# Decoder trunk on eight cores: both norms transposed by transposing transfers instead of by TensorE, and the first group reordered

### Which function is being tuned?

```python
def rmsnorm(x, g):
    xf = x.astype(jnp.float32)
    y = xf * lax.rsqrt(jnp.mean(xf * xf, axis=-1, keepdims=True) + EPS)
    return (y * g.astype(jnp.float32)).astype(x.dtype)

def mixer_block(h, hist_b, hist_c, spatial_fn, w_in, ...):
    z = h @ w_in                                   # 1024 -> 2304
    za_u, za_v, zb_a, zb_g, zc_b, zc_c, zc_x = jnp.split(z, ...)
    ya = jax.nn.gelu(za_u) * spatial_fn(layernorm(jax.nn.gelu(za_v), ...), ws_tril, a_bias)
    xb = jnp.concatenate([hist_b, zb_a * jax.nn.sigmoid(zb_g)], axis=1)
    yb = jax.nn.silu(layernorm(causal_dwconv(xb, b_conv_w) + b_conv_b, ...))   # width 31
    xc = jnp.concatenate([hist_c, zc_c * zc_x], axis=1)
    yc = zc_b * causal_dwconv(xc, c_conv_w)                                    # width 3
    return jnp.concatenate([ya, yb, yc], axis=-1) @ w_out, ...

for l in range(DEPTH):                             # DEPTH = 2, D = 1024
    x = x + mixer_block(rmsnorm(x, norm1_g[l]), ...)
    h = rmsnorm(x, norm2_g[l])
    x = x + jnp.square(jax.nn.relu(h @ w_ff1[l])) @ w_ff2[l]        # 1024 -> 4096 -> 1024
y = rmsnorm(x, norm_f_g)
```

### What does the change do?

Norm 1: SP transposes each tile of `xn` straight into `hT`. Norm 2: SP stores `xn` untransposed to `hd`, and the load of `h2T` transposes tile by tile. TensorE's transposes (`norm_t`, `n1`, `n2`), ScalarE's copies (`n1v`, `n2v`), the bf16 identity and the two tiles that shared memory (`uv`) go. In the first group the two setups and some taps stand in the steps A3 and A4, and SP's loads of the next rows, of the second norm's weights and of `gfb` come after some blocks of `w_in`. In the first block of a piece the units of the first half of its tiles come first. Taps per unit, three slot weights and the order of `glu` and `ystat` change as well.

```diff
-WEIGHT = [2, 2, 2, 2, 2, 2, 2, 2, 2, 2, 2, 2, 4, 4, 3, 2]
+WEIGHT = [2, 2, 2, 2, 2, 2, 2, 2, 2, 2, 2, 2, 5, 3, 3, 2]
...
-def unit1(k, i):
+def unit1(k, b, i):
     ng = len(groups1(k))
-    uh, j = i // (4 * ng), i // 4 % ng
+    if b == 0:
+        j, uh = i // 8, i // 4 % 2
+    else:
+        uh, j = i // (4 * ng), i // 4 % ng
     return uh, j, uh * 4 + i % 4
+def first_use(k, b, i):
+    return i in [min(x for x in range(n1u(k)) if unit1(k, b, x)[0] == uh) for uh in range(2)]
+def last_use(k, b, i):
+    return i in [max(x for x in range(n1u(k)) if unit1(k, b, x)[0] == uh) for uh in range(2)]
+def squares_for(k, b, t):
+    j = 0 if t < groups1(k)[0][1] else 1
+    return max(x for x in range(n1u(k)) if unit1(k, b, x)[1] == j) + 1
...
-    hd = [nc.dram_tensor("hd%d" % i, [17, 128, D], BF16).ap() for i in range(L)]
+    hd = [nc.dram_tensor("hd%d" % i, [T, D], BF16).ap() for i in range(L)]
...
 # SP
             def store_h(m):
-                t0, n = tile0(m), nt(m)
-                sp.wait_ge(S.a_nv, NC(qn2(m) + 1))
-                sp.dma_start(out=hd[ly(m)][t0:t0 + n].rearrange("t p f -> p t f"),
-                             in_=h2s[:, 0:n, :, :].rearrange("p t c n -> p t (c n)")).then_inc(S.hds, 16)
+                t0, n, q = tile0(m), nt(m), qn2(m)
+                sp.wait_ge(S.d_xn, NC(q + 1))
+                sp.dma_start(out=hd[ly(m)][t0 * 128:(t0 + n) * 128, :].rearrange("(t p) d -> p t d", p=128), in_=xn[:, 0:n, :]
+                             ).then_inc(S.hds, 16)
             def load_h2(k, j):
...
-                sp.dma_start(out=h2T[:, t0:t0 + n, :, :].rearrange("p t c n -> p t (c n)"),
-                             in_=hd[FLY[k]][FT0[k] + t0:FT0[k] + t0 + n].rearrange("t p f -> p t f")).then_inc(S.h2l[j], 16)
+                for t in range(t0, t0 + n):
+                    r = (FT0[k] + t) * 128
+                    sp.dma_start_transpose(out=h2T[:, t, :, :], in_=hd[FLY[k]][r:r + 128, :]).then_inc(S.h2l[j], 16)
+            def transpose_n1(m):
+                if m > 0:
+                    sp.wait_ge(S.p_b, m)
+                for tt in range(nt(m)):
+                    sp.wait_ge(S.d_xn, NC(qn1(m)) + tt + 1)
+                    sp.dma_start_transpose(out=hT[:, :, tt * 128:(tt + 1) * 128], in_=xn[:, tt, :]).then_inc(S.htl, 16)
...
             for l in range(L):
-                if l == 1:
-                    load_x(1)
-                    load_gb(0, 1)
...
-            sp.dma_start(out=gfb[:], in_=norm_f_g.unsqueeze(0).partition_broadcast(128)).then_inc(S.gfl, 16)
+            transpose_n1(0)
+            sp.wait_ge(S.win[3], 32)
+            load_x(1)
+            sp.wait_ge(S.win[6], 32)
+            load_gb(0, 1)
...
-                for pos in ("A9", "B", "N1", "A1", "A2"):
+                units(units_at(m, "A9"))
+                if m + 1 < NM:
+                    transpose_n1(m + 1)
+                for pos in ("B", "N1", "A1", "A2"):
                     units(units_at(m, pos))
...
 # TensorE
             def a1(m):
                 pe.wait_ge(S.win[0], 32 * (ly(m) + 1))
-                pe.wait_ge(S.a_nv, NC(qn1(m) + 1))
+                pe.wait_ge(S.htl, 16 * TI(m + 1))
...
-            def norm_t(q, banks):
-                for tt in range(NSEQ[q]):
-                    pe.wait_ge(S.d_xn, NC(q) + tt + 1)
-                    for c in range(8):
-                        ins = pe.transpose(psb[banks[tt]][:, c * 128:(c + 1) * 128], xn[:, tt, c * 128:(c + 1) * 128], ident_bf[:])
-                    ins.then_inc(S.p_nt, 1)
...
             for m in range(NM):
+                if m == 0:
+                    setup(0)
                 a3(m)
                 units(units_at(m, "A3"))
                 a4(m)
+                if m == 0:
+                    setup(1)
                 units(units_at(m, "A4"))
-                if m > 0:
-                    n2(m - 1)
...
-                if m == 0:
-                    setup(0)
                 units(units_at(m, "A9"))
                 spatial(m)
                 units(units_at(m, "B"))
-                if m + 1 < NM:
-                    n1(m + 1)
                 units(units_at(m, "N1"))
                 if m + 1 < NM:
                     a1(m + 1)
...
 # ScalarE
             def norm_sq(m, q):
-                if q > 0:
-                    act.wait_ge(S.p_nt, NC(q))
+                if q == qn1(m):
+                    if m >= 2:
+                        act.wait_ge(S.hds, 16 * (m - 1))
+                    elif m == 1:
+                        act.wait_ge(S.htl, 16 * TI(1))
+                elif m + 1 < NM:
+                    act.wait_ge(S.htl, 16 * TI(m + 2))
+                else:
+                    act.wait_ge(S.hds, 16 * m)
...
-            def n2v(m):
-                act.wait_ge(S.p_sp, 2 * (m + 1))
-                act.wait_ge(S.d_ya, 2 * (m + 1))
-                for tt in range(nt(m)):
-                    act.wait_ge(S.p_nt, NC(qn2(m)) + tt + 1)
-                    act.activation(out=h2s[:, tt, :, :], in_=psb[6 + tt].rearrange("p (c n) -> p c n", c=8), func=AF.Copy
-                                   ).then_inc(S.a_nv, 1)
...
 # VectorE
-                        some_taps(m, 2)
+                        some_taps(m, 3 if kind == 1 else 1)
...
                 units(units_at(m, "A3"), m, 9)
+                if m == 0:
+                    setup(0)
+                    some_taps(m, 8)
                 cx(m)
                 if m > 0:
                     norm_x(m - 1, qn2(m - 1), 1)
+                else:
+                    some_taps(m, 12)
+                    setup(1)
...
                 some_taps(m, 62)
+                nx = m + 1 if m + 1 < NM else None
+                if m + 1 < NM:
+                    glu(m + 1)
                 ystat(m)
                 if m + 1 < NM:
-                    glu(m + 1)
-                units(units_at(m, "C1"), None)
+                    some_taps(m + 1, 3)
                 ynorm(m)
-                nx = m + 1 if m + 1 < NM else None
+                units(units_at(m, "C1"), nx)
                 units(units_at(m, "C2"), nx, 9)
```

More of the change, by code:

```diff
@@ L252, in build_nc @@
         hT = sb("hT", [128, 8, 256], BF16)
-        uv = sb("uv", [128, 2, D], BF16)
+        uT = sb("uT", [128, 4, 256], BF16)
+        vn = sb("vn", [128, 2, DA], BF16)
         cat = sb("cat", [128, 8, 256], BF16)
@@ L270, in build_nc @@
         rlt = sb("rlt", [128, 3 * 384], BF16)
-        ident_bf = sb("ident_bf", [128, 128], BF16)
         hst = sb("hst", [128, 256], F32)
@@ L285, in build_nc @@
         xnf = xn[:].rearrange("p t d -> p (t d)").bitcast(F32)
[L286 to L289, removed]
         yt = tcp[:].rearrange("p (t c) -> p t c", t=2)
@@ L379, in build_nc @@
         S.d_xn = sem("d_xn")
-        S.p_nt = sem("p_nt")
-        S.a_nv = sem("a_nv")
+        S.htl = sem("htl")
         S.p_c = sem("p_c")
@@ L613, in sync_engine @@
                     spill()
+                    sp.dma_start(out=gfb[:], in_=norm_f_g.unsqueeze(0).partition_broadcast(128)).then_inc(S.gfl, 16)
                 if m == 8:
@@ L696, in au @@
                     pe.wait_ge(S.win[5], 32 * (ly(m) + 1))
+                    pe.wait_ge(S.d_g, m + 1)
                 if m > 0:
-                    pe.wait_ge(S.a_nv, NC(qn2(m - 1) + 1))
-                else:
-                    pe.wait_ge(S.d_g, 1)
+                    pe.wait_ge(S.d_wo, 2 * TI(m))
+                    pe.wait_ge(S.d_yt, TI(m))
+                    if isamp(m - 1):
+                        pe.wait_ge(S.a_st, NSS * (ly(m - 1) + 1))
                 proj(m, 6 + j, 5, j * 256)
@@ L734, in spatial @@
                     ins.then_inc(S.p_sp, 1)
-            def norm_t(q, banks):
-                for tt in range(NSEQ[q]):
-                    pe.wait_ge(S.d_xn, NC(q) + tt + 1)
-                    for c in range(8):
-                        ins = pe.transpose(psb[banks[tt]][:, c * 128:(c + 1) * 128], xn[:, tt, c * 128:(c + 1) * 128], ident_bf[:])
-                    ins.then_inc(S.p_nt, 1)
-            def n1(m):
-                if m > 0:
[L747 to L754, removed]
-                if m + 1 < NM:
[L756 to L759, removed]
             def hist(m):
@@ L767, in hist @@
                 pe.wait_ge(S.hst, 16 * (n + 1))
-                pe.wait_ge(S.a_nv, NC(qn1(m + 1) + 1))
+                pe.wait_ge(S.d_yc, m + 1)
                 r = 120 if i < 4 else 32
@@ L790, in c1 @@
                 pe.wait_ge(S.d_tap, 62 * (m + 1))
[L791 to L794, removed]
+                pe.wait_ge(S.a_u, 2 * (m + 1))
                 for tt in range(nt(m)):
@@ L859, in setup @@
                 pe.wait_ge(S.d_cst, 3)
-                pe.wait_ge(S.consts, 6)
+                pe.wait_ge(S.consts, 5)
                 for hg in range(2):
@@ L880, in f1 @@
                 u = b1(k) + b * n1u(k) + i
-                uh, j, hc = unit1(k, i)
+                uh, j, hc = unit1(k, b, i)
                 t0, n_t = groups1(k)[j]
-                if i % (n1u(k) // 2) == 0:
```

(55 more changed lines are left out.)

### What did one profiled run look like?

How to read it: one execution, slowest core, us unless ns; L and a number is a source line. 1 busy time by engine, 2 the same in 40 slices (tenths; PEclk the granted TensorE clock), 3 DMA queues, 4 the chain that set the end, 5 groups by cost and what they waited for, 6 DMA issues and landing times.

```text
span 1659.4 us, 29677 instructions; the slowest of 8 cores (1643.7 to 1659.4 us)
## 1 busy us (share of the span) xinstructions
PE 1473.3 (89%) x9434; PEld 890.1 (54%) x9434; DVE 979.6 (59%) x2124; ACT 629.3 (38%) x1298; POOL 282.7 (17%) x432
## 2 busy tenths in 40 slices
PE   3667967998989999989999999999998998987997
PEld 2445544674656555546556555555555455544554
DVE  1776575685757673747675766765657573642223
ACT  1223423452344234344335335335245244344334
POOL 4202212021111112312111111111112111111111
PEclk8679988999999999999999999999999999998999
DMA  9966989665669666999955589555468665469992
GB/s 183 153 138 114 189 117 197 130 136 102 115 139 235 111 114 105 182 187 253 180 77 118 78 180 216 118 79 117 74 150 220 114 113 79 96 131 215 122 123 84
DMA packets 172121, 231.72 MB, mean 140 GB/s; under 512 B 7262, under 2 KB 141634, under 8 KB 171970
## 3 DMA queue, kind: packets, MB, share of 16 engines
q0 software_dynamic: 135232, 131.09, 54.9%
q1 hardware_dynamic: 36738, 98.73, 18.3%
HBM read 313.87 MB, written 46.99 MB: 217 GB/s over the span
## 4 chain that ended last, share of the span: by engine, by line
PE 76%; DVE 7%; issue 6%; DMA 6%; ACT 3%; POOL 1%; DVEq 0%; ACTq 0%; POOLq 0%; SPq 0%
PE ps L910 26%; PE ps L894 25%; PE ps L645 11%; PE ps L826 7%; DVE xn L1244 3%; PE ps L689 3%; DMA Win<-w_in 3%; DVE acc L1231 2%; DMA h2T<-hd 2%; DMA hd<-uv 1%; PE ps L741 1%; DVE ps L1379 1%; DVE XF L1431 1%; DVE tcp L1400 1%; PE ps L810 1%
## 5 line engine op out<-in xcount | busy, mean ns | idle before, releaser
L894 PE MATMUL ps<-h2T,W 128*128 128x384 bf16 (+1 forms) x3328 | 518.9, 312 | 34.9 <-DMA h2T<-hd 25.7
L910 PE MATMUL ps<-W,aT 128*128 128x512 bf16 x2176 | 505.1, 387 | 17.3 <-DVE XF L1431 16.0
L894 PEld LDWEIGHTS ps<-h2T,W 128*128 128x128 bf16 x3328 | 328.6, 100 | 195.0 <-issue 45.7
L1231 DVE SCALAR_TENSOR_TENSOR acc<-G,cA,acc 128x256 f32<-128x256 f32 x960 | 400.3, 478 | 0.5
L1431 DVE TENSOR_TENSOR XF<-ps,XF 128x512 f32<-128x512 f32 x272 | 187.6, 690 | 299.5 <-PE ps L910 299.0
L910 PEld LDWEIGHTS ps<-W,aT 128*128 128x128 bf16 x2176 | 214.1, 99 | 266.6 <-issue 40.3
L1119 ACT ACTIVATE rlt<-ps 128x384 bf16<-128x384 f32 (+1 forms) x416 | 187.0, 450 | 403.6 <-PE ps L894 402.1
L1534 POOL DMA_DIRECT2D W<-w_ff x224 | 170.5, 765 | 844.2 <-PE ps L910 469.6
L645 PE MATMUL ps<-hT,Win 128*128 128x256 bf16 (+1 forms) x2016 | 238.2, 274 | 22.5 <-DMA Win<-w_in 16.8
L645 PEld LDWEIGHTS ps<-hT,Win 128*128 128x128 bf16 x2016 | 192.5, 100 | 66.5 <-issue 28.4
L1134 ACT ACTIVATE aT<-rlt 128x384 bf16<-128x384 bf16 (+1 forms) x416 | 194.9, 475 | 0.0
(11 more groups left out here) (119 smaller groups left out, 713.5 us busy)
## 6 DMA issues: line engine op xcount, KB each, us to landing
W<-w_ff POOLq DMA_DIRECT2D x224, 512.0 KB, 8.2
XF<-xm SPq DMA_DIRECT2D x34, 512.0 KB, 12.4
xm<-XM SPq DMA_DIRECT2D x16, 1024.0 KB, 4.6
xf<-XF SPq DMA_DIRECT2D x17, 512.0 KB, 12.5
y<-XF SPq DMA_DIRECT2D x17, 512.0 KB, 3.2
XM<-xin SPq DMA_DIRECT2D x8, 1024.0 KB, 9.4
hd<-uv SPq DMA_DIRECT2D x16, 512.0 KB, 9.4
XM<-xf SPq DMA_DIRECT2D x8, 1024.0 KB, 9.2
```

What stands on the lines that cost most here:

```text
L894: ins = pe.matmul(ps[u % 2][:, 0:n], lhsT=W[uh][:, c, hc % 4 * 128:(hc % 4 + 1) * 128], rhs=h2T[:, t0:t0 + n_t, c, :], start=(c == 0), sto ...
L910: ins = pe.matmul(ps[2 + u % 2][:], lhsT=aT[:, c, t * 128:(t + 1) * 128], rhs=W[2 + half][:, c, :], start=(c == 0), stop=(c == 7))
L1231: ins = dve.scalar_tensor_tensor(out=dst, in0=src, scalar=bcw(l, k, c), in1=dst, op0=ALU.mult, op1=ALU.add)
```

### How long did it take before?

| what | before |
|---|---|
| time, median of the runs | 1660.41 us |
| profiled execution, its own time | 1661.04 us |
| span of the profiled core (slowest of 8: 1643.7 to 1659.4 us) | 1659.4 us |
| TensorE busy | 1473.3 us (89%) |
| VectorE busy | 979.6 us (59%) |
| ScalarE busy | 629.3 us (38%) |
| GpSimd busy | 282.7 us (17%) |
| chain that ended last | PE 76%, DVE 7%, issue 6%, DMA 6%, ACT 3% |
| DMA queues, share of 16 engines | GpSimd's 54.9%, SP's 18.3% |
| granted TensorE clock, mean, eight cores | 0.953 to 0.965 |

### What was expected?

The prediction took TensorE, busy 89% of the span, to bound the kernel. About 82 us won less 34 us of new waits for transposing transfers gave 48 us less: 1612 us, range 1565 to 1690.

### Faster or slower?

Slower: a run takes 7.7% more time than it did.

The changed kernel takes 1789.24 us (median, 1786.57 to 1791.56), the kernel before 1660.41 us beside it (1656.95 to 1668.51). The ratio is 1.0765, with a 95% interval of 1.0714 to 1.0817: slower by 7.65%, about 127 us. Executions in the slower state that every kernel here can fall into are left out of every comparison, as is one of 1709.64 us of the kernel before, with which its median is 1664.46 us.

A forecast was written before the change was run, and what follows sets the result against it.

The forecast's parts named there:

- 82 us won: Sum of gains on TensorE: transposes 31 us, their waits 24.7 us, the first group 18 us, the unit order about 8 us.
- 2 us of new wait in each of 17 groups: TensorE's next projection waits for norm 1's transposing pair, taken as 7 us against about 5 us available: 34 us lost.
- The 5 us: Time left in a steady group for two transposing transfers before TensorE, ahead by the removed work, needs the rows: about 5 us.
- The start: First group: setup moves into TensorE's waits for input weights, and loads not yet needed move behind the weights: 18 us gained.
- The new unit order: First block of a piece: eight units on the first half of the rows come first, saving about 8 of 25.7 us waiting.
- taking the transposes out of its queue: Both norms: eight matmuls per 128-row tile leave TensorE; the 68 tiles give back about 31 us.
- The waits of the transposes for the normalised rows: TensorE's waits before its transposes, 24.7 us, were to leave its queue along with them.
- The named way to end slower: A transposing pair takes 12 us, losing 7 us in each of 17 groups: 119 us against 82 us won, about 1697 us.

### Why was the prediction wrong?

The forecast was 1612 us, a gain of 48 us: 82 us won, 34 us lost to a new wait. Measured was 1789.24 us, against 1660.41 us before.

- **Main cause.** TensorE stood still 198.3 us, in 15 of 18 groups, until the transposing transfers had written the rows of norm 1 for its next projections. With that norm alone put back on TensorE and all the rest of the change kept, the kernel took 1615.14 us: the transfers cost 174 us, and the rest of the change gained 46 us on the 1661 us of the kernel before in that comparison.
- **The step that failed: 2 us of new wait in each of 17 groups, 34 us.** It was nearly six times too small. The sum set a transposing pair of tiles, priced at 7 us after a plain store of the same size (9.4 us), against 5 us that TensorE was to leave it. There is no one price. Alone, a pair lands about 4.7 us after its issue begins; with two weight loads in flight the same pair needed 18.9 us, and the weight loads of this kernel take half of the DMA engines' time. With the later weights cut to one thirty-second the changed kernel took 1695.67 us, 94 us less, and that pair 4.86 us; the same cut gave the kernel before only 18.5 us. The 5 us failed too, though for less: they were read from one group of the kernel before, where the projection began 6.2 us after the rows were ready. In 11 of that kernel's 16 groups of two tiles it began less than 5 us after, and in the changed kernel TensorE asked less than 3 us after in 11 of the 15 groups that waited.
- **What the sum did not have at all: the queue ahead of a transfer.** SP issues in order. At the five ends of a piece it had stores and loads of up to 3 MB each way to issue at about the time when the rows came ready; at one of them the transfers began 12.8 us late, and at two they began 1.2 and 2.4 us late into engines still full of those stores and loads. With those stores and loads moved behind the transfers the kernel took 1723.67 us, 66 us less. With that order and the small weights together it took 1651.65 us.
- **The start: 18 us of gain were put on it; it lost.** The wait for the input weights was seen; what the transposing transfers of the first two groups would meet was not. The first pair was issued 12.9 us after its rows were ready, behind bias loads on SP, and the projection came 21.1 us later, while the weights took 84.6% of the engines' time. The first projection began at 49.4 us where it had begun at 16.9 us, and the first output projection at 128.0 instead of 100.5 us. With norm 1 of those two groups alone back on TensorE the kernel took 1748.2 us, 41 us less. With norm 1 wholly on TensorE the first output projection began at 88.8 us, so the other moves at the start did gain 12 us of the 18.
- **The new unit order: 8 us less waiting for the reloaded rows of the MLP.** The wait rose, from 25.7 to 38.0 us. Those loads transpose too, which the sum left at nothing, and one batch of four needed 19.45 us to issue; with little weight traffic the wait was 17.1 us. That the transposing makes the rise is likely but not shown: no run put norm 2 alone back.
- **What was right.** TensorE bounds the kernel, and taking the transposes out of its queue freed what was forecast: 31 us were put on it, and its busy time fell by 39.2 us. The waits of the transposes for the normalised rows, 24.7 us, did go with them, but the wait in their place is eight times as long. The named way to end slower, a pair that takes 12 us, 1697 us in all, had the right mechanism and a price still too low.

The parts do not add up exactly: 41 us for the start, 66 us for what stands ahead of the transfers and about 75 us through the weight traffic (the 94 us less the 18.5 us) make 182 us against 174 us, and the second and third overlap.

How a small packet fares in the engines beside a large one was not tried by itself. By the packet records, one packet of a transposing pair took 21 ns in the quiet group (57.3% of 16 engines for 4.8 us, over 2112) and 79 ns beside the weights (54.2% of 16 engines for 19.2 us); it carries 248 bytes. A weight packet carries 991 bytes and took 137 ns there (73.1% of 16 engines for 19.2 us, over 1634), against 108 ns in the mean of the whole kernel (51.0% of 16 engines for 1787 us, over 135232). The Trainium skill, "DMA: Bandwidth & Descriptors", section on queues, rings and completion order, says that each DMA engine goes round its queues packet by packet. The trace fits that in part: the small packets were slowed most. But at 21 and 108 ns the packets of both queues would take an estimated 13.8 us on the 16 engines, and the pair needed 18.9 us; the rest stays open, since no run here changed the size of the packets alone.

### What carries over to other kernels?

Before work moves from a busy engine to a transfer, look at what else is on the DMA engines and on the issuing queue in that very stretch, and price the transfer once quiet and once beside it; the median of another transfer tells neither. Read the time it has in every group, not in one. A transfer that an engine waits for must stand ahead of stores and loads that nobody waits for, and it needs more slack than its loaded time, which here was four times the quiet one. Where the slack is less than 5 us, eight transposes of TensorE, which took 0.6 us in the mean here, are cheaper than a transfer that takes none of its time.

### What did the runs show of the hardware?

A transposing batch also holds up its issuer: three of norm 2's transfers took 5.4 to 13.5 us of SP's time to issue, where a quiet pair of norm 1's took 2.58 us, so everything behind them on SP comes late as well. The Trainium skill, "Advanced Engine Details and Errata", section on the X-bar transpose, calls these transfers as fast as regular ones on Trainium2; no run here set the two side by side in a quiet stretch, but over the whole kernel the median tile of 256 KB took 7.5 us to land, about what 512 KB of weights took (8.8 us).

The stops cost TensorE a little more than their own length. In the wait that ended at 604.62 us it got the lower clock (columns: stretch, busy us of PE, PEld, DVE, ACT and POOL, granted clock, DMA share, GB/s):

```profile
594.50:604.60 10.10, 0.00 (x0) 0.01 (x1) 0.00 (x0) 0.00 (x0) 0.00 (x0) 0.50 0.97 305
957.80:962.60 4.80, 1.50 (x15) 1.14 (x13) 4.59 (x9) 1.94 (x6) 0.00 (x0) 1.00 0.57 109
```

The granted clock there was 0.50 (1.2 GHz), and the 16 matmuls behind it, still at 0.50, took 3.57 us; behind the short wait at 962.53 us, at 1.00 (2.4 GHz), they took 1.91 us. The busy time of all these projections rose from 238.2 to 249.9 us, and the mean granted clock of the eight cores fell from 0.958 to 0.923.
